# Sample query and key rows spread over the partitions by DMA through a scratch in device memory, and four state buffers instead of five

**Trace summary.** One profiled execution on the slowest core, in us unless ns is written; L12 is line 12 of the kernel. 1 busy time (PEld: TensorE's weight loads), 2 busy tenths in 40 slices (PEclk: granted clock), 3 DMA queues, 4 the chain that ended last, 5 costly groups with the idle time before them and its releaser, 6 DMA issues.

```text
span 1429.6 us, 29321 instructions
## 1 busy us (share of the span) xinstructions
PE 1403.7 (98%) x11956; PEld 1373.8 (96%) x11956; DVE 727.2 (51%) x1254; ACT 560.4 (39%) x819; POOL 74.3 (5%) x148
## 2 busy tenths in 40 slices
PE   5999999999999999999999999999999999999997
PEld 4999999999999999999898989999999999999997
DVE  5654545454344667773475566744663333333333
ACT  4544444443223587723434535323453222221221
POOL 1000000000000200000121112100010000000000
PEclk9999999999999999999999999999999999999998
DMA  9554555555332422223253535432322233223231
GB/s 372 164 165 159 171 167 166 158 173 160 96 90 87 144 86 69 86 87 111 89 156 97 169 111 165 132 104 82 97 89 88 88 94 96 89 84 94 83 92 61
DMA packets 50742, 174.04 MB, mean 122 GB/s; under 512 B 6736, under 2 KB 8848, under 8 KB 50288
## 3 DMA queue, kind: packets, MB, share of 16 engines
q1 hardware_dynamic: 44352, 151.68, 34.4%
q0 software_dynamic: 6032, 19.25, 4.0%
q10 hardware_dynamic: 288, 2.13, 0.4%
HBM read 161.28 MB, written 11.75 MB: 121 GB/s over the span
## 4 chain that ended last, share of the span: by engine, by line
PE 93%; DVE 3%; SPq 1%; DMA 1%; ACT 1%; issue 1%; POOL 0%; DVEq 0%; ACTq 0%; POOLq 0%
PE big L636 49%; PE big L643 24%; PE big L654 6%; PE bank L672 4%; PE bank L990 1%; PE bank L981 1%; DMA adaw<-w_ada 1%; PE big L721 1%; PE bank L949 1%; PE bank L996 1%; PE big L741 1%; SPq L474 1%; DVE xn_l L1560 1%; PE big L835 1%; PE bank L1014 1%
## 5 line engine op out<-in xcount | busy, mean ns | idle before, releaser
L1480 DVE TENSOR_TENSOR w_l<-raw,w_h 128x1024 fp32r<-128x1024 f32 (+2 forms) x272 | 321.3, 1186 | 344.8 <-ACT w_h L1059 340.4
L636 PE MATMUL big<-xn_h,w_h 128*128 128x260 f32 x2096 | 424.0, 283 | 0.9 <-ACT tb L1156 0.5
L636 PE MATMUL big<-xn_l,w_h 128*128 128x260 f32 x2096 | 422.2, 283 | 0.0
L1059 ACT ACTIVATE w_h<-raw 128x1024 fp32r<-128x1024 f32 (+2 forms) x272 | 276.3, 1020 | 232.3 <-PE big L643 228.5
L636 PEld LDWEIGHTS big<-xn_h,w_h 128*128 128x128 f32 x2096 | 323.3, 188 | 2.6 <-ACT w_h L1059 0.7
L636 PEld LDWEIGHTS big<-xn_l,w_h 128*128 128x128 f32 x2096 | 322.5, 188 | 0.0
L643 PE MATMUL big<-xn_h,w_l 128*128 128x260 f32 x2096 | 273.2, 283 | 0.0
L643 PEld LDWEIGHTS big<-xn_h,w_l 128*128 128x128 f32 x2096 | 261.2, 188 | 0.0
L636 PE MATMUL big<-hid_h,w_h 128*128 128x260 f32 x564 | 113.3, 282 | 0.0
L636 PE MATMUL big<-hid_l,w_h 128*128 128x260 f32 x564 | 113.1, 282 | 0.0
L1599 DVE TENSOR_TENSOR tb<-tb,big 128x520 f32<-128x520 f32 x43 | 29.9, 696 | 121.2 <-PE big L643 121.2
(11 more groups left out here) (392 smaller groups left out, 1722.0 us busy)
## 6 DMA issues: line engine op xcount, KB each, us to landing
raw<-ff_in SPq DMA_DIRECT2D x88, 512.0 KB, 3.6
raw<-w_mix SPq DMA_DIRECT2D x81, 512.0 KB, 3.7
raw<-w_ada SPq DMA_DIRECT2D x55, 512.0 KB, 3.7
raw<-ff_out SPq DMA_DIRECT2D x32, 512.0 KB, 3.5
adaw<-w_ada SPq DMA_DIRECT2D x17, 512.0 KB, 14.2
cst_c<-st_C POOLq DMA_DIRECT2D x32, 256.0 KB, 4.3
o_Cs<-cst_c POOLq DMA_DIRECT2D x32, 256.0 KB, 3.3
raw<-ff_out SPq DMA_DIRECT2D x16, 384.0 KB, 3.2
```

Source lines behind the costliest of these rows:

```text
L636: nc.tensor.matmul(out[:, hf, 0:HALF], wh[:, w], b[:, k0 + i, hf * HALF:(hf + 1) * HALF], start=first and i == 0 and b is xh, stop=False)
L1059: A(w_h[c % RING][:, from_:width], raw[:, c % RING, from_:width], ACT.Copy).then_inc(w_hi_ready, 1)
L1480: V.tensor_tensor(w_l[c % RING][:, from_:width], raw[:, c % RING, from_:width], w_h[c % RING][:, from_:width], ALU.subtract).then_inc(w_lo ...
```

**Old kernel.**

- median of 3 runs: 1431.8 us (1431.76 to 1432.58)
- span of the profiled execution: 1429.6 us
- TensorE busy (matmul): 1403.7 us, 98%
- VectorE busy: 727.2 us, 51%
- ScalarE busy: 560.4 us, 39%
- GpSimd busy: 74.3 us, 5%
- queue of GpSimd's DMAs: 19.25 MB, 4.0% of 16 engines' span
- load of a state (256 KB), issue to landing, median: 4.3 us
- store of a state (256 KB), issue to landing, median: 3.3 us

**Reference program.**

```python
log_past = bcum + m[..., None]
m_t = jnp.maximum(log_past, jnp.max(log_d, axis=-1))
past_w = jnp.exp(log_past - m_t)
num = past_w[..., None] * jnp.einsum('bhtd,bhde->bhte', qs, C) + jnp.einsum('bhts,bhse->bhte', s, vc)
h = num / jnp.maximum(jnp.abs(den), jnp.exp(-m_t))[..., None]
C_new = decay[..., None, None] * C + jnp.einsum('bhs,bhsd,bhse->bhde', w_s, kc, vc)
```

**Patch.** Query and key rows of a head are taken from PSUM to SBUF by ScalarE in one piece (8 x 512), written to a scratch in device memory by ScalarE's queue, and read back by GpSimd's queue with a broadcast, one row (2 KB) to all 128 partitions, into one of two buffers. Rows 0 and 1 of a head are requested at once, row b+2 behind the store of state b. The "kq" products and their turns in the PSUM banks go, and so does VectorE's subtraction for the low part of the rows. There are four state buffers instead of five.

```diff
-STATES = 5
+STATES = 4
...
 for _i in range(-1, NMIX):
     for _key in AFTER[_i]:
-        JOB[_key] = M_MIX + len(JOB)
+        if _key[0] != "kq":
+            JOB[_key] = M_MIX + len(JOB)
...
-        qk_rows = sb("qk_rows", [P, 2 * HD], F32R)
+        row_b = sb("row_b", [P, 2 * HD])
+        qk_rows = sb("qk_rows", [P, 2 * HD])
...
+        spread = [ssq[:, 0:2 * HD], row_b[:, :]]
+        dram_rows = nc.dram_tensor("dram_rows", (HEADS, NB, 2 * HD), F32, kind="Internal").ap()
...
             def store_state(n):
-                wait_taken(pool, JOB["kq", n // NB, n % NB])
+                pool.wait_ge(state_done, n + 1)
...
+            def spread_row(n):
+
+                pool.dma_start(spread[n % 2], dram_rows[n // NB, n % NB:n % NB + 1, :].broadcast_to([P, 2 * HD])
+                               ).then_inc(row_in[n % 2], 16)
+
+            pool.wait_ge(state_out, 16 * 3)
             for h in range(HEADS):
+                pool.wait_ge(row_out, 16 * (h + 1))
+                for b in range(2):
+                    spread_row(h * NB + b)
                 weight_sums(h)
                 for b in range(NB):
                     n = h * NB + b
                     store_state(n)
+                    if b + 2 < NB:
+                        spread_row(n + 2)
                     if n + STATES < HEADS * NB:
                         load_state(n + STATES)
...
-                elif kind == "kq":
-
-                    wait_taken(pe, JOB["qk", h, 0])
-                    ins = nc.tensor.matmul(out[:, 0:2 * HD], sel2[:, b:b + 1].broadcast_to([P, P]), qk_rows[:, :],
-                                           start=True, stop=True)
...
                 elif kind == "qk":
 
-                    act.wait_ge(job_done, computed(m))
-                    A(qk_rows[0:NB, :], src[0:NB, :], ACT.Copy).then_inc(qk_hi, 1)
...
+                    if h:
+                        act.wait_ge(row_out, 16 * h)
+                    take(key, qk_rows[0:NB, :], src[0:NB, :], ACT.Copy)
+                    wait_taken(act, m)
+                    act.dma_start(dram_rows[h], qk_rows[0:NB, :]).then_inc(row_out, 16)
...
-            def sample_state(h, b, src, free):
+            def sample_state(h, b):
 
                 n = h * NB + b
                 state = cst_c[:, n % STATES, :, :]
-                q_row, kd_row = src[:, 0:HD], src[:, HD:2 * HD]
+                q_row, kd_row = spread[n % 2][:, 0:HD], spread[n % 2][:, HD:2 * HD]
                 dve.wait_ge(c_scaled, n + 1)
+                dve.wait_ge(row_in[n % 2], 16 * (n // 2 + 1))
...
-                elif kind == "qk":
-                    done()
-                    dve.wait_ge(qk_hi, h + 1)
-                    V.tensor_tensor(qk_rows[32:32 + NB, :], src[0:NB, :], qk_rows[0:NB, :], ALU.subtract
-                                    ).then_inc(free, 1)
```

More of the change, by code:

```diff
@@ L389, in build @@
         fm_ready = sem("fm_ready")
-        qk_hi = sem("qk_hi")
+        row_out = sem("row_out")
+        row_in = [sem(f"row_in{i}") for i in range(2)]
+        state_done = sem("state_done")
         c_in = [sem(f"c_in{i}") for i in range(STATES)]
@@ L506, in _ @@
             nc.gpsimd.tensor_tensor(sel2[:, :], ident[:, 0:NB], ident[:, 32:32 + NB], ALU.add).then_inc(const_ready, 1)
-            nc.gpsimd.memset(qk_rows[:, :].bitcast(F32), 0.0).then_inc(const_ready, 1)
             nc.gpsimd.memset(fm_rows[:, :, :].bitcast(F32), 0.0).then_inc(const_ready, 1)
@@ L915, in _ @@
             pe.wait_ge(cs32_ready, 1)
-            pe.wait_ge(const_ready, 7)
+            pe.wait_ge(const_ready, 6)
             for c in range(0, 4):
@@ L941, in small_job @@
                 kind, a, b = key
+                if kind == "kq":
+                    return
                 m = JOB[key]
@@ L1235, in _ @@
                 A(tb[2 + kt % 2][:, :], x[:, kt, :], ACT.Square).then_inc(sq_ready, 1)
-            act.wait_ge(const_ready, 7)
+            act.wait_ge(const_ready, 6)
             A(warm[:, :], eps_t[0:1, :], ACT.Sqrt)
@@ L1330, in small_job @@
                 kind, h, b = key
+                if kind == "kq":
+                    n = h * NB + b
+                    if n == 0:
+                        wait_taken(act, JOB["srow", 0, 0])
+                    act.wait_ge(c_in[n % STATES], 16 * (n // STATES + 1))
+                    A(cst_c[:, n % STATES, :, :], cst_c[:, n % STATES, :, :], ACT.Identity,
+                      scale=rsb[:, h, 1, b:b + 1]).then_inc(c_scaled, 1)
+                    return
                 m = JOB[key]
@@ L1907, in sample_state @@
                 V.tensor_tensor_reduce(kd_row, state[:, 1, :], q_row, 1.0, 0.0, ALU.mult, ALU.add,
-                                       sres[:, 1, b:b + 1]).then_inc(free, 1)
+                                       sres[:, 1, b:b + 1]).then_inc(state_done, 1)
             def sample_outputs(h):
-                wait_taken(dve, JOB["kq", h, NB - 1])
+                dve.wait_ge(state_done, NB * (h + 1))
                 link(V.scalar_tensor_tensor(hm[:, :, NP_:T], sres[:, :, :], QSCALE,
@@ L1917, in small_job @@
                 kind, h, b = key
+                if kind == "kq":
+                    sample_state(h, b)
+                    if b == NB - 1:
+                        sample_outputs(h)
+                    return
                 m = JOB[key]
@@ L1987, in small_job @@
                     sample_denominator(h, src, free)
[L1988 to L1992, removed]
             for i, (what, j) in enumerate(MIX):
```

**Forecast.** TensorE was taken to bound the stretch of the heads; stalls behind VectorE's late rows eat the 7.7 us saved and add 1.5 us in three heads and 2.4 in head 3: 1431.8 + 1.5 + 2.4 = 1435.7, so 1436 us, range 1425 to 1446.

**Effect.** Slower: a run takes 1.2% more time than it did.

The changed kernel takes 1448.1 us (median of 4 runs, 1447.13 to 1450.63) against 1431.8 us (1431.65 to 1432.58): a ratio of 1.0116, 95% interval 1.0102 to 1.013. It is 16.3 us slower, and 2 us above the range that was forecast.

A forecast was written before the change was run, and what follows sets the result against it.

The forecast's parts named there:

- the mechanism: VectorE's line: row b+2 is spread only after state b's store, from GpSimd's queue, which stands until each store lands.
- the sum: Whole kernel: 1431.8 + 1.5 (three heads) + 2.4 (head 3) = 1435.7, so 1436 us.
- The gain of the 32 products: TensorE's chain in the heads: 32 one-hot products leave, 3.2% of 240 us, 7.7 us, 1.9 us a head.
- In head 0: Samples 4 to 7: late rows end sample 7 near 740.8, weight half near 742.2; TensorE wants it at 739.8.
- 0.5 us, in each of three heads: TensorE in three heads: the stall eats the 1.9 us saving and adds 0.5 us each, 1.5 us in all.
- Head 3 was to lose 2.4 us: Sample 7 slips about 4.9 us, not 7; the product starting at 918.15 gets its low half near 920.6.
- Four states for five: State buffers: four in place of five put one more reload on the same waits; no size given.
- The strongest way to the other side: Spreads and stores land in 3 us or less, most of the 7.7 us stays: 1425 us; faster by over 0.2%: 0.22.

**Why the prediction was wrong.**

The forecast was 1436 us in a range of 1425 to 1446; it was 1448.1. The direction was right, and so was the mechanism as far as it went: a wait of VectorE's for rows that TensorE cannot absorb. A cost that the sum left out, the lower clock behind a stall, and two stalls that it took too small made the difference.

The main cause, first: with two row buffers a row can be asked for only when the state two before it is done, and then it takes over 4 us to come. The four states at the end of head 0 run 4.2 to 5.4 us apart instead of 1.8, VectorE's next weight halves and products come late, and TensorE, which had no idle time in this stretch, stands for 17.6 us and then runs part of its work at the lower clock. With five states in both, going from two row buffers to five took the kernel from 1452.2 to 1424.5 us, with no stall left, though the spreads landed no sooner (5.6 us in the median against 4.4 and 4.9 in the changed kernel). Against the changed kernel's 1448.1 us that is 23.7 us; the products that went had paid for 7.3 of them.

- *The gain of the 32 products was taken as 7.7 us, their share of the chain.* Right: the kernel that has the gain and no stall measured 7.3 and, again, 8.3 us below the one before. Adding up what is listed for them would have been too much (11.0 us busy, a median of 0.42 us each, in which neighbours overlap); in the stream they come 0.24 us apart, and the chain shows that.
- *In head 0: row 6 near 734.4 us, row 7 near 739, state 7 done near 740.8, the weight half near 742.2 and wanted at 739.8, so a stall of 2.4 us.* This held. States 6 and 7 started at 736.19 and 740.42 and the half was there at 743.7, 1.5 us later than said; TensorE came to it 1.4 us later too (at 741.2), and its wait was 2.5 us, and 2.3 in head 1. A spread took 4.4 to 4.9 us in the median, not the 3.6 to 4 us of one store, and the store of state 3, which holds row 6 back, took 5.1 to 5.4 us to land in the four heads. The trace before had that too (4.7 us in head 0), and the forecast took its store time from the next one.
- *"0.5 us, in each of three heads": the stall less the gain, and head 2 like heads 0 and 1.* This is the step that failed. From head to head (start of the score products), the changed kernel took 3.0 us more than the one before in head 0, 1.2 in head 1 and 6.4 in head 2: 10.7 us where 1.5 were forecast. In head 0 the products behind the stall ran slower, which cost 1.8 us. In head 2 the stall itself was 6.4 us: behind heads 0 and 1 come two steps without small jobs, but behind head 2 the transposes of head 3 follow at once, and their eviction by ScalarE stands behind a product of VectorE's that needs the samples.
- *Head 3 was to lose 2.4 us, as its last four states have no reload.* It lost 6.4 us. Its weight half came 6.4 us late, not 4.9 (at 932.45 us, where the time before, moved by the 11.6 us that this head began later, gives 926.0): the first of its four stores still stood behind the landing of the store of state 3 (5.1 us). TensorE waited 5.7 us, and the product behind ran 2.5 us slower.
- *The granted clock was left out altogether.* Behind the stall of 6.4 us TensorE's products came 0.43 us a pair, then again 0.24, and the product behind the 5.7 us stall took 8.3 us instead of 5.75. Taken one by one against the same pieces of the kernel before, the stretches behind the four stalls are 1.8, 0.3, 1.8 and 2.5 us longer (4.84 against 3.03, 3.29 against 3.03, 6.05 against about 4.3 and 8.26 against 5.75 us): 6.4 us. That fits what is left of the 23.7 us when the idle 17.6 are taken off, 6.1. Filling the stalls with products nobody reads bears it out: the clock stayed at 1.00 throughout the heads, and the time fell to 1444.1 us here, by 4.0 in the medians but with one execution of four not faster, and by 6.9 us in the kernel with two rows and five states (1452.2 to 1445.3), clear of all noise.
- *Four states for five.* Said to put one more reload on the same waits, with no price. In the kernel before, four states alone gave 1433.2 us, 1 to 2 us more; six rows and four states stood 5 us above five rows and five states (1429.3 against 1424.5). In the kernel as changed, the fifth state back made it slower, 1452.2 us: part longer stalls, part clock.
- *The strongest way to the other side, 1425 us if stores and spreads land in 3 us.* They did not. That the kernel without the wait would take 1425 us was right, and more row buffers gave it.

That this wait is set by the landing of DMAs fits with the Trainium skill, "DMA: Bandwidth & Descriptors", section "Anatomy of one DMA", which gives a DMA from GpSimd a fixed cost of about 2 us besides its bytes, most of it the receipt of the last write. By its fit a DMA of 256 KB would take about 2.6 us, an estimate from that page. In the trace only the quickest come near it (2.3 us for the fastest store of a state, 3.4 in the median), and the spreads took 4.4 to 4.9 us in the median. The measurement decides. They stand behind a store and beside weights; which of the two holds them up no run shows.

The clock's two levels are in the Trainium skill too, "TensorE: Matmul & The Clock Gate", section "What's actually happening": 1.2 GHz after idleness and 2.4 GHz when busy. The trace agrees: windows of 0.50 and of 1.00, and 20 products in 4 us where 35 ran before.

What stays open: which stall lowers the clock could be read only after the fact (the one of 2.3 us in head 1 did not, the one of 2.5 in head 0 did).

**What to carry to other kernels.**

Before an on-chip product is replaced by a round trip through memory, count how many of the results are wanted back to back: the ring of buffers must hold enough requests to cover the trip (here a trip of over 4 us against 1.7 us of work each: two buffers gave 1448.1 and 1452.2 us, three 1429.4, five 1424.5; four were not tried). Here the room was found in a tile that is idle at that stage. A queue that waits for a store to land delays every request behind it, so keep short-notice requests out of its way or ask for them early. Where TensorE has no idle time, price a stall as the stall plus the slower clock behind it, and follow each late engine to the next step that needs it, head by head, since the slack differs.

**What the runs showed of the hardware.**

- Stalls of 2.5, 6.4 and 5.7 us cost more than themselves: for some microseconds behind each the granted clock was 0.50 and products of 260 columns came about 0.21 us apart instead of 0.12. Behind the one of 2.3 us it stayed at 1.00. From 875 to 880 us in the changed kernel the clock was 0.50 with 14 products in 3.0 us of busy time, and by 885 us it was back:

```profile
875.00:880.00 5.00, 3.00 (x14) 3.01 (x15) 4.26 (x9) 3.05 (x5) 1.08 (x2) 0.50 0.64 210
880.00:885.00 5.00, 5.00 (x41) 4.98 (x40) 2.46 (x10) 4.23 (x8) 1.61 (x3) 0.92 0.64 210
885.00:890.00 5.00, 5.00 (x45) 4.93 (x43) 1.84 (x5) 4.57 (x9) 0.00 (x0) 1.00 0.16 32
```

- 15.7 us of useless products made the kernel with two rows and five states 6.9 us faster, and giving ScalarE its fifth state buffer, which cut its wait for reloads from 23.7 to 9.5 us, made the changed kernel 4 us slower: with the clock in play, less waiting in one engine is not always less time.
- 27 broadcasts of one 2 KB row to 128 partitions (256 KB each, about 7 MB) cost nothing that could be measured beside a stream of weights, at a DMA share of 0.5 to 0.6: 1423.9 us without them, 1424.5 and 1423.5 with them.
